# Expert values added by four 64x64 quarters of TensorE instead of the whole 128x128 array

**Profile.** One profiled execution on the slowest core, in us unless ns is written; L12 is line 12 of the kernel. 1 busy time (PEld: TensorE's weight loads), 2 busy tenths in 40 slices (PEclk: granted clock), 3 DMA queues, 4 the chain that ended last, 5 costly groups with the idle time before them and its releaser, 6 DMA issues. The chain is left out here.

```text
span 3515.2 us, 29650 instructions
## 1 busy us (share of the span) xinstructions
PE 2759.5 (79%) x9820; PEld 1551.2 (44%) x9820; DVE 2006.4 (57%) x4941; ACT 934.4 (27%) x2066; POOL 1381.0 (39%) x914
## 2 busy tenths in 40 slices
PE   4799999877887877777877777379997577777776
PEld 1477467665443323333333333148577543423332
DVE  2234631365556787777778775225424566678775
ACT  0223552212222222222222221022443222222221
POOL 0323033423444444544454443034145345454442
PEclk9899999988999999999999999689998799899999
DMA  7312002415889999999999998543124389999997
GB/s 294 144 60 96 13 25 96 144 38 217 332 304 359 421 421 421 422 421 421 421 421 413 422 420 363 215 190 140 38 84 162 125 343 362 353 422 422 421 421 316
DMA packets 136844, 977.57 MB, mean 278 GB/s; under 512 B 17648, under 2 KB 18706, under 8 KB 23284
## 3 DMA queue, kind: packets, MB, share of 16 engines
q0 software_dynamic: 110592, 805.36, 56.5%
q1 hardware_dynamic: 22288, 165.10, 12.4%
q10 hardware_dynamic: 3812, 5.23, 0.4%
HBM read 974.48 MB, written 1.15 MB: 278 GB/s over the span
## 5 line engine op out<-in xcount | busy, mean ns | idle before, releaser
L1562 PE MATMUL ps<-arena 128*128 128x512 f32 x3072 | 1513.7, 640 | 479.0 <-ACT arena L1316 478.4
L1249 POOL DMA_INDIRECT arena<-in_peer_rows,arena x768 | 907.3, 1181 | 1090.1 <-PE ps L1562 1022.3
L1562 PEld LDWEIGHTS ps<-arena 128*128 128x128 f32 x3072 | 594.4, 203 | 1336.8 <-ACT arena L1316 721.4
L1447 DVE SCALAR_TENSOR_TENSOR arena<-arena 128x1024 f32<-128x1024 f32 x768 | 937.2, 1227 | 417.4 <-DMA arena<-in_peer_rows,arena 415.7
L630 POOL TENSOR_TENSOR mixer_w_low<-arena,mixer_w_high 128x2048 fp32r<-128x2048 f32 x66 | 309.0, 4682 | 404.0 <-ACT mixer_w_high L649 403.9
L1316 ACT ACTIVATE arena<-ident,act_out_p 128x128 f32<-128x128 f32 x768 | 266.6, 394 | 386.8 <-DVE act_out_p L1472 382.2
L1339 ACT ACTIVATE act_out_p<-act_in_p 128x2 f32<-128x2 f32 x384 | 77.9, 203 | 871.4 <-DVE arena L1447 870.8
L432 PE MATMUL ps<-mixer_h_high,mixer_w_high 128*128 128x512 f32 (+1 forms) x704 | 146.6, 351 | 38.0 <-PEq L159 24.2
L1472 DVE TENSOR_TENSOR act_out_p<-act_out_p,arena 128x2 f32<-128x2 f32 x384 | 77.1, 201 | 171.4 <-ACT act_out_p L1339 163.5
L649 ACT ACTIVATE mixer_w_high<-arena 128x2048 fp32r<-128x2048 f32 x66 | 125.9, 1907 | 90.9 <-PEq L918 90.9
L432 PEld LDWEIGHTS ps<-mixer_h_high,mixer_w_high 128*128 128x128 f32 x704 | 113.2, 193 | 66.1 <-issue 48.9
(11 more groups left out here) (216 smaller groups left out, 3105.1 us busy)
## 6 DMA issues: line engine op xcount, KB each, us to landing
arena<-in_w_in SPq DMA_DIRECT2D x54, 1024.0 KB, 4.8
arena<-in_w_ada SPq DMA_DIRECT2D x24, 2048.0 KB, 15.2
arena<-in_peer_w_q SPq DMA_DIRECT2D x16, 1024.0 KB, 6.1
arena<-in_peer_rows,arena POOLq DMA_INDIRECT x768, 21.5
arena<-in_w_out SPq DMA_DIRECT2D x8, 1024.0 KB, 4.8
arena<-mod SPq DMA_DIRECT2D x12, 512.0 KB, 6.8
arena<-in_na_bias SPq DMA_DIRECT2D x2, 2048.0 KB, 9.5
arena<-in_w_br_a SPq DMA_DIRECT2D x4, 1024.0 KB, 4.8
```

What stands on the lines that cost most here:

```text
L1249: pool.indirect_dma_start(out=rows[buf_of(n)], out_offset=None, in_=table, in_offset=bass.IndirectOffsetOnAxis(ap=idx[:, t % 2, s:s + 1], ...
L1447: dve.scalar_tensor_tensor(out=rows[b][:, 0:D], in0=rows[b][:, 0:D], scalar=1.0, in1=h2[:, t, :], op0=ALU.mult, op1=ALU.mult, accum_out=ac ...
L1562: ins = pe.matmul(acc(t)[:, half, :], diag[:, n % ND, :], rows[b][:, D + half * 512:D + (half + 1) * 512], start=n % SLOTS == 0, stop=n % ...
```

**Timings so far.**

| what | value |
| --- | --- |
| median of 3 runs | 3515.8 us (3513.31 to 3519.92) |
| profiled execution, own time | 3517.08 us |
| profiled execution, span | 3515.2 us |
| PE busy | 2759.5 us (79%) |
| DVE busy | 2006.4 us (57%) |
| POOL busy | 1381.0 us (39%) |
| ACT busy | 934.4 us (27%) |
| HBM traffic over the span | 278 GB/s |
| gathers (queue q0) | 110592 packets, 805.36 MB |

**Computes.**

```python
def chunk(args):                       # 128 tokens
    hc, ic, gc = args                  # tokens, expert numbers, gates
    u = jnp.take(u_tab, ic, axis=0)    # 128 tokens x 8 heads x 16 experts x 1024
    a = jax.nn.gelu(jnp.einsum('cd,chkd->chk', hc, u), approximate=False)
    v = jnp.take(v_tab, ic, axis=0)
    return jnp.einsum('chk,chkd->cd', a * gc, v)
...
x = layer_norm(ALPHA * x + g2 * peer(h, ...), ln2_g[l], ln2_b[l])
```

**Change tried.** The diagonal of a slot becomes a 128x64 matrix: row p has its weight in column p modulo 64, made from a new constant ident64. TensorE multiplies its upper and its lower 64 rows apart, and each by both halves of v, the results going to different halves of the PSUM partitions: four matmuls of 64x64 weights and 512 columns for each slot, where there were two of 128x128 weights and 512 columns. Half of the sums land on the partitions of the other 64 tokens. At the end of a tile ScalarE copies these to memory, two matmuls with an identity bring them to the right partitions, and the first multiplication of finish is done in four pieces of 64x512 instead of one of 128x1024. The square root's place in ScalarE's order moves from group 5 to group 6 of the next tile. act_in and act_out move to other addresses.

```diff
+                pool.tensor_tensor(ident64[:], ident[:, 0:P // 2], ident[:, P // 2:P], ALU.add).then_inc(setup_done, 1)
...
-    diag = at(148, ND, P)
+    diag = at(148, ND, P // 2)
+    cross = at(128, 512)
...
-    ACC_BANKS = (6, 4)
+    ACC_BANKS, CROSS_BANKS = (6, 4), (0, 1)
+    LEFT, RIGHT = slice(0, 64), slice(64, 128)
...
-                    act.activation(diag[:, n % ND, :], ident[:], ACT.Copy, scale=act_out[:, n % SLOTS:n % SLOTS + 1]
+                    act.activation(diag[:, n % ND, :], S["ident64"][:], ACT.Copy, scale=act_out[:, n % SLOTS:n % SLOTS + 1]
                                    ).then_inc(diag_ready, 1)
+
+            def sides_out(t):
+
+                act.wait_ge(v_added, (t + 1) * SLOTS)
+                act.activation(cross[LEFT, :], acc(t)[LEFT, 1, :], ACT.Copy)
+                act.activation(cross[RIGHT, :], acc(t)[RIGHT, 0, :], ACT.Copy).then_inc(sides_copied, 1)
...
-                if g % GROUPS == 5 and g >= GROUPS:
+                if g % GROUPS == 2 and g >= GROUPS:
+                    sides_out(g // GROUPS - 1)
+                if g % GROUPS == 6 and g >= GROUPS:
...
+            sides_out(NQT - 1)
...
-                step(dve.tensor_tensor(resid, acc(t).rearrange("p a b -> p (a b)"), g2[:, t // 2, :], ALU.mult))
+                g_ = g2[:, t // 2, :]
+                dve.tensor_tensor(resid[LEFT, 0:512], acc(t)[LEFT, 0, :], g_[LEFT, 0:512], ALU.mult)
+                step(dve.tensor_tensor(resid[RIGHT, 512:D], acc(t)[RIGHT, 1, :], g_[RIGHT, 512:D], ALU.mult))
+                yield
+                dve.wait_ge(sides_moved, t + 1)
+                dve.tensor_tensor(resid[RIGHT, 0:512], ps[RIGHT, CROSS_BANKS[0], :], g_[RIGHT, 0:512], ALU.mult)
+                step(dve.tensor_tensor(resid[LEFT, 512:D], ps[LEFT, CROSS_BANKS[1], :], g_[LEFT, 512:D], ALU.mult))
                 dve.sem_inc(acc_taken, 1)
...
+            def sides_across(t):
+
+                pe.wait_ge(sides_copied, t + 1)
+                if t:
+                    pe.wait_ge(acc_taken, t)
+                pe.matmul(ps[RIGHT, CROSS_BANKS[0], :], ident[LEFT, LEFT], cross[LEFT, :], start=True, stop=True)
+                pe.matmul(ps[LEFT, CROSS_BANKS[1], :], ident[RIGHT, RIGHT], cross[RIGHT, :], start=True, stop=True
+                          ).then_inc(sides_moved, 1)
...
-                for half in range(2):
-                    ins = pe.matmul(acc(t)[:, half, :], diag[:, n % ND, :], rows[b][:, D + half * 512:D + (half + 1) * 512],
-                                    start=n % SLOTS == 0, stop=n % SLOTS == SLOTS - 1)
+                for bank, own in ((0, LEFT), (1, RIGHT)):
+
+                    for half, side in ((0, LEFT), (1, RIGHT)):
+                        ins = pe.matmul(acc(t)[side, bank, :], diag[own, n % ND, :],
+                                        rows[b][own, D + half * 512:D + (half + 1) * 512],
+                                        start=n % SLOTS == 0, stop=n % SLOTS == SLOTS - 1)
                 ins.then_inc(v_added, 1)
+                if n >= SLOTS and n % SLOTS == 5:
+                    sides_across(t - 1)
+            sides_across(NQT - 1)
```

More of the change, by code:

```diff
@@ L107, in program @@
         ident = sb("ident", [P, P])
+        ident64 = sb("ident64", [P, P // 2])
         ones = sb("ones", [P, P])
@@ L127, in program @@
         S = dict(placed=placed, h_parts=h_parts, h_whole=h_whole, raw=raw, w_parts=w_parts, nc=nc, a=a,
-                 scratch=scratch, out=out, sb=sb, sem=sem, at=at, ps=ps, x=x, ident=ident, ones=ones,
+                 scratch=scratch, out=out, sb=sb, sem=sem, at=at, ps=ps, x=x, ident=ident, ident64=ident64, ones=ones,
                  ones_but_first=ones_but_first, rope_cos=rope_cos, rope_sin=rope_sin, iota16=iota16, eps_ln=eps_ln,
@@ L144, in _ @@
                 pool.wait_ge(setup_done, 6)
+                pool.tensor_tensor(ident64[:], ident[:, 0:P // 2], ident[:, P // 2:P], ALU.add).then_inc(setup_done, 1)
+                pool.wait_ge(setup_done, 7)
         for l in range(DEPTH):
@@ L1153, in peer @@
     gsum = sbn("gsum", [P, PEER_H])
-    act_in = sbn("act_in", [P, SLOTS])
-    act_out = sbn("act_out", [P, SLOTS])
+    act_in, act_out = at(150, SLOTS), at(150.5, SLOTS)
     stats, mv, sd = sbn("pstats", [P, 2, 6]), sbn("pmv", [P, 2]), sbn("psd", [P, 1])
@@ L1167, in peer @@
     dot_done, v_added = sem("dot_done"), sem("v_added")
+    sides_copied, sides_moved = sem("sides_copied"), sem("sides_moved")
     gelu_ready, weight_ready, diag_ready = sem("gelu_ready"), sem("weight_ready"), sem("diag_ready")
```

**After the run.** Change in run time: -0.55%.

The changed kernel takes 3496.13 us in the median of 5 runs (3493.05 to 3496.82), the kernel before 3513.31 us beside it (3510.22 to 3519.92). The ratio is 0.9945, with a 95% interval of 0.9931 to 0.996: 17.2 us less, where 47 us were forecast.

What follows compares the result with a forecast made beforehand. The prediction took DMA transfers to bind the twelve-buffer slots, and value matmuls that free the next gather's buffer to hold 38.4% of the early chain. 3515.8 - 49 + 2 gave about 3469 us, range 3435 to 3522 us.

Steps and rivals of the forecast that it cites:

- Four quarters overlap, row halves too: Value matmuls: eight quarter records at 0.13 us each make a slot 1.04 us, against 1.72 us in the chain.
- The way to slower: Early slots: upper and lower row halves take turns, 2.1 us a slot, 45 us more, 3561 us; any slowdown over 0.2%: 0.14.
- The twelve-buffer slots gain nothing: Expert stages' later slots: DMA moves 421 GB/s at share 1.01, so a faster matmul brings nothing.
- The ceiling, 98 us from 421 GB/s: Early six-buffer stretches, at 334 and 350 GB/s, would be 56 and 42 us shorter at 421 GB/s.
- the forecast's 270 and 250 us: Lengths of the two early stretches with six row buffers, the only place where time could be won.
- 38.4% of the chain, shortened by 40%, is 79 us, of which 60% stays: Early slots: value matmuls' chain share times their shortening over 520 us; DMA at 0.89 and 0.92 leaves 49 us.
- The ends of the layers: Behind each layer's last slot: two copies, two moving matmuls and a split multiplication cost some 1 us net per layer.

**Why the forecast of 47 us was too large.**

The main cause of the measured 17.2 us (3513.31 to 3496.13 us) is the earlier release of the row buffers in the first 90 slots of each layer. The value matmuls of a slot take 1.25 us there instead of 2.08, and with the wait for TensorE ahead of them 1.5 to 1.8 us of a buffer's turn go (from one gather's issue to the next gather's into the same buffer). That made these early stretches 19.0 and 7.5 us shorter, 26.5 us in all; 3.3 us more ahead of the first layer's gathers, 4.7 between the layers and 0.8 at the end stand against it. That TensorE's time lies on the path was tested: with the value matmuls cut to 64 of their 512 columns the kernel took 3466.92 us, 29.2 us less again.

- **Four quarters overlap, row halves too: right.** The forecast took 0.13 us for each record, 1.04 us for a slot of eight. The shortest early slot takes 1.04 us, and two slots together 1.95 us at the full clock. The way to slower, row halves that take turns at 2.1 us for a slot, did not happen.
- **The twelve-buffer slots gain nothing: right.** They hold 421 GB/s before and after, and their stretches changed by 0.9 and 2.2 us.
- **The ceiling, 98 us from 421 GB/s: too high.** With GpSimd's subtraction for the later queries' weights cut to an eighth, the changed kernel reached a DMA share of 0.99 in the second layer's early slots at 393 GB/s. The 8,192-byte packets took 328 ns on average there, against 314 ns in the late slots of the first layer. At 393 GB/s the forecast's 270 and 250 us would have been 41 and 27 us shorter, an estimate of 68 us. The GB/s column alone hid that.
- **The step that failed: 38.4% of the chain, shortened by 40%, is 79 us, of which 60% stays.** 26.5 us came, a third. The 40% was right (2.08 to 1.25 us for an early slot of the first layer); what failed is the step from the chain to the time, and the 60% was a guess from the DMA shares of 0.89 and 0.92. The share was read over 48 us of the second layer, where 220 us give 34.0%, and carried over to the first layer, which the chain of the last instruction doesn't show. More than that, the share doesn't tell the gain. The value matmuls' part did halve, from 34.0% to 16.9% over the same 220 us, but gathers and dot products took its place, 33.4% to 40.9% and 5.0% to 14.2%. With five row buffers instead of six the matmuls hold only 23.2% of the chain there, and the change is worth 19.3 us in the second layer's early slots instead of 7.5. What the trace shows in place of the share is a buffer's turn. It holds its own slot's matmuls and the queue ahead of them, 1.5 us of saving in the first layer, of which 1.35 us came through: 1.35 / 6 for each slot, times 89, is 20 us, and 19.0 were measured. In the second layer 1.81 us were saved and 0.54 us came through: 8 us, and 7.5 were measured. These turns were read after the change, so they account for the gain and didn't foretell it.
- **Where the rest went: in part open.** In the second layer the wait from a gather's issue to its dot product grew from 8.31 to 9.29 us, and the dot product from 1.22 to 1.40 us. Two pairs of runs bear on it. With five row buffers instead of six, where the DMA engines are less loaded (a share of 0.80 to 0.82 before the change), the change is worth 46.0 us in the early stretches, and 34.6 us in all (3590.78 to 3556.14 us). Of the 19.5 us more, a fifth of 26.5 us or 5 us is plain arithmetic, the same saving in each turn spread over five slots. Of the other 14 us, 10 lie in the second layer, where the wait for the data grew by 0.45 us and not by 0.98; the other 4 lie in the first, where that wait grew by 0.30 us with five buffers and not at all with six, so it isn't their source. With GpSimd's subtraction cut to an eighth the change is worth 33.5 us in the early stretches, and 23.3 us in all (3490.13 to 3466.87 us), although the DMA share before it was higher, 0.92 and 0.97 instead of 0.87 and 0.92. So a DMA share near its limit doesn't by itself hold the gain back, and the wait that grew in the second layer has no cause that these runs single out. The 7 us more than 26.5 are what the subtraction holds, by its collision with VectorE or otherwise, and 7 us are near the spread of single runs. There is no wall: removing seven eighths of the matmuls' columns still brought 28.7 us in the early stretches.
- **The clock was left out, and cost little.** The forecast had no term for it. The granted clock fell from 0.92 to 0.80 in the first layer's early window, 880 to 1150 us, and from 0.93 to 0.76 in the twelve-buffer slots. With six idle filler matmuls behind every second early slot, which brought it back to 0.93 and 0.90 there, a slot's value matmuls gained about 0.1 us and the kernel took 3510.24 us, 14.1 us more.
- **Behind quarters a query block takes longer: left out of the sum.** The eight query records between two slots took 1.85 us in the first layer and 0.95 us in the second before the change, and 2.04 and 1.15 us after it (medians, from the end of the slot's matmuls ahead of the block to the end of the block), 0.19 us more for each of 60 blocks in the two layers' early slots, 11 us of TensorE's time. How much of it reaches the time wasn't tested.
- **The ends of the layers: about right at the end, low between the layers.** The forecast had 1 us for the copies, moving matmuls and split multiplication at the end of each layer. The last layer's end grew by 0.8 us. Between the first layer's last dot product and the second layer's first gather there are 4.7 us more, of which 0.8 us are the same end; the rest lies in small steps behind it, in the barrier, the modulation's loads and the first matmuls of the expert stage, and no run isolated it.

Left open: why the first layer passes nearly all of the saving on and the second a third. The first layer's queries are twice as wide (512 against 256 columns), and its DMA share is lower (0.87 against 0.92 before the change), but no run exchanged the widths. The share alone isn't the reason: with GpSimd's subtraction cut the first layer was at 0.92 too, and the change was still worth 22.4 us there against 11.1 in the second. The narrower diagonal (0.34 us instead of 0.39) and the four quarters weren't timed apart.

**What to carry to other kernels.**

A share of the chain of waits doesn't tell what a faster piece brings: here a third of the forecast chain time arrived, and with five row buffers the smaller share gave the larger gain. Work out instead what one turn of the scarce buffer loses, and divide by the number of buffers. TensorE's own part alone, 0.83 and 0.81 us of a turn, gives 12 us for each layer by this rule, an estimate that is under the 19.0 us of the first and over the 7.5 us of the second, because the queue ahead shrank too and the wait for the data can grow. The DMA share doesn't tell how much arrives: with GpSimd's subtraction cut the change was worth no less at 0.92 and 0.97 than at 0.87 and 0.92 in the kernel as it is. For the ceiling, use the share rather than the best GB/s seen in another stretch. Here the quarters paid only where TensorE held a buffer that a gather waited for.

**What the runs showed of the hardware.**

**Four 64x64 quarters really run at once in float32.** The eight records of an early slot, 512 columns each, took 1.04 us at the shortest, against 1.88 us for the four records on the whole array. The Trainium skill, "TensorE: Matmul & The Clock Gate", Part 3 (Packing small matmuls), describes tiles that run at the same time in one array; this trace agrees, with two slots of eight records each in 1.95 us.

**A whole-array matmul behind quarters waits.** Two slots of the second layer with a query block between them in the chain, first before the change:

```profile
2842.85 1.72 PE ps L1562 x4
2844.57 0.95 PE ps L1521 x8
2845.53 1.72 PE ps L1562 x4
```

and after it:

```profile
2852.03 1.16 PE ps L1593 x8
2853.19 1.14 PE ps L1541 x8
2854.33 1.02 PE ps L1593 x8
```

The same eight query records hold the chain for 0.95 us behind whole-array matmuls and for 1.14 us behind quarters, and the median over the early slots says the same, 0.95 and 1.15 us. Before the change a block's first record starts 0.56 us (median) ahead of the end of the slot's records, after it 0.07 us. The Trainium skill, "TensorEngine Tiling (Array Packing)", Key Properties, states that a change of the tiling mode drains TensorE; this trace agrees: the overlap is gone, and such a block takes 0.19 us more.

**A faster TensorE is granted a slower clock.** In the twelve-buffer stretch PE was busy for 583.01 of 750 us at a granted clock of 0.93, and after the change for 432.08 us at 0.76. The pair of slots at 3473.61 us, behind 2.98 us of idle time, took 3.58 us; the next, behind 1.34 us, took 1.95 us. The windows over these two pairs give a granted clock of 0.54 and 1.00:

```profile
3473.60:3477.20 3.60, 3.58 (x16) 0.80 (x16) 2.00 (x3) 0.20 (x1) 0.00 (x0) 0.54 0.04 18
3478.50:3480.50 2.00, 1.95 (x16) 0.51 (x16) 0.00 (x0) 0.22 (x1) 0.00 (x0) 1.00 0.00 0
```

These are the two levels, 1.2 and 2.4 GHz. The mean value-matmul time of a late slot, 1.55 us, is half again the 1.04 us that a slot can take, and it cost nothing here, where the DMA engines set the pace: the late stretches didn't get longer.

**A dot product on VectorE waits while GpSimd subtracts.** GpSimd and VectorE in the changed kernel:

```profile
2840.29 0.94 POOL L1254 DMA_INDIRECT arena<-in_peer_rows,arena  x1 [0.49 <-PE ps L1593]
2840.69 4.00 DVE L1467 SCALAR_TENSOR_TENSOR arena<-arena 128x1024 f32<-128x1024 f32 x1 [1.62 <-DMA arena<-in_peer_rows,arena]
2841.24 2.35 POOL L1225 TENSOR_TENSOR w_low_p<-arena,w_high_p 128x1024 fp32r<-128x1024 f32 x1
...
2843.75 1.75 POOL L1254 DMA_INDIRECT arena<-in_peer_rows,arena  x1 [0.16 <-issue]
```

The dot product took 4.00 us instead of 1.22, beside a subtraction of 2.35 us. In the early slots of the second layer seven dot products took over 1.4 us, and each overlaps a subtraction. In the kernel before none did there, since smaller instructions met all eight subtractions:

```profile
2858.30 2.35 POOL L1220 TENSOR_TENSOR w_low_p<-arena,w_high_p 128x1024 fp32r<-128x1024 f32 x1
...
2859.08 1.60 DVE L1472 TENSOR_TENSOR act_out_p<-act_out_p,arena 128x2 f32<-128x2 f32 x1
2860.60 1.21 DVE L1447 SCALAR_TENSOR_TENSOR arena<-arena 128x1024 f32<-128x1024 f32 x1
...
2860.80 1.83 POOL L1249 DMA_INDIRECT arena<-in_peer_rows,arena  x1 [0.16 <-issue]
```

The gates' multiplication (L1472) took 1.60 us instead of its usual 0.16. So the change moved a collision from a small instruction to a large one. By the Trainium skill, "GPSIMD Engine Reference", section 8 (Key points), GpSimd shares its SBUF interfaces with VectorE and contends with instructions that have two SBUF inputs; the dot product has two, and this trace agrees: with the subtraction cut, the mean went from 1389 to 1227 ns.
